# Maximum chunks of forgetting attention: between score tiles instead of between weighings

## What was changed

`scores` takes the list of chunks, and puts them ahead of its four score tiles in the way in which they stood ahead of the four weighings. The chunks beside the weighing of unit i now stand between the score tiles of unit i + 2, just ahead of that weighing, which then runs without chunks. The order of the chunks among themselves is the same. The last two units, with no later scores, keep theirs between the weighings.

```diff
-        def scores(i):
+        def scores(i, between=()):
             h, u = divmod(i, UNITS)
...
             lo = first_col(u)
             for b in range(UNIT):
+                for x in between[len(between) * b // UNIT:len(between) * (b + 1) // UNIT]:
+                    score_chunk(x)
                 j = UNIT * u + b
                 out = tile_of(i, b)
...
         for i in range(NU):
+            extra = beside[divmod(i, UNITS)]
             if i + 2 < NU:
-                scores(i + 2)
-            extra = beside[divmod(i, UNITS)]
+                scores(i + 2, extra)
+                extra = []
             for b in range(UNIT):
                 for x in extra[len(extra) * b // UNIT:len(extra) * (b + 1) // UNIT]:
                     score_chunk(x)
```

## The computation

```python
def _block_sweep(q, k, v, block_bias, scale):
    def one(args):
        i, qi = args
        logits = jnp.einsum('bhqd,bhkd->bhqk', qi, k).astype(jnp.float32) * scale
        probs = jax.nn.softmax(logits + block_bias(i), axis=-1)
        return jnp.einsum('bhqk,bhkd->bhqd', probs.astype(v.dtype), v)
...
    h = RMSNorm(x); fq, fk, fv, f_logit, q_lat, kv_lat, k_rope_raw = split(h @ w_in)
    log_f = jax.nn.log_sigmoid((f_logit + b_f).astype(jnp.float32))
    logcum = jnp.cumsum(log_f, axis=1).transpose(0, 2, 1)
    def fox_bias(i):                      # causal, and decayed by the forget gates
        return jnp.where(mask, cq[..., None] - logcum[:, :, None, :], -jnp.inf)
    o_fox = _block_sweep(q, k, v, fox_bias, 1.0 / math.sqrt(FOX_HD))
    o_mla = _block_sweep(q_mla, k_mla, v_mla, chunk_bias, ...)   # latent attention, 8 heads
    x = x + concat([o_fox, o_mla]) @ w_o
    x = x + square(relu(RMSNorm(x) @ w_ff1)) @ w_ff2, then a last RMSNorm
```

## Baseline

| | |
|---|---|
| time, median of 3 runs | 692.35 us (691.2 to 692.36) |
| span of the profiled execution, slowest core | 690.5 us |
| spans of the 8 cores | 682.9 to 690.5 us |
| TensorE busy | 660.9 us (96%) |
| TensorE weight loads busy | 577.4 us (84%) |
| VectorE busy | 495.3 us (72%) |
| ScalarE busy | 323.1 us (47%) |
| GpSimd busy | 95.3 us (14%) |
| forgetting attention, units (from the trace) | about 283 to 401 us |

### One profiled run, no edit

One profiled execution on the slowest core, in us unless ns is written; L12 is line 12 of the kernel. 1 busy time (PEld: TensorE's weight loads), 2 busy tenths in 40 slices (PEclk: granted clock), 3 DMA queues, 4 the chain that ended last, 5 costly groups with the idle time before them and its releaser, 6 DMA issues.

```text
span 690.5 us, 10904 instructions; the slowest of 8 cores (682.9 to 690.5 us)
## 1 busy us (share of the span) xinstructions
PE 660.9 (96%) x4230; PEld 577.4 (84%) x4230; DVE 495.3 (72%) x842; ACT 323.1 (47%) x509; POOL 95.3 (14%) x73
## 2 busy tenths in 40 slices
PE   4879999999999999999999999999999999999995
PEld 4878989989899898688888876768788889999993
DVE  5587989999897888566776587859766555555544
ACT  5653443744644464553344243432475444444443
POOL 2222412224214105230000011000000000000001
PEclk9999999999999999899999999999999999999998
DMA  7772623325323317645544041203547655555521
GB/s 189 212 213 84 198 66 90 99 62 146 108 63 97 124 47 159 152 97 133 113 93 109 16 153 28 95 1 93 182 126 228 210 194 189 183 183 183 184 91 61
DMA packets 71091, 87.25 MB, mean 126 GB/s; under 512 B 37368, under 2 KB 55608, under 8 KB 70392
## 3 DMA queue, kind: packets, MB, share of 16 engines
q1 hardware_dynamic: 71041, 86.57, 43.1%
HBM read 72.79 MB, written 13.80 MB: 125 GB/s over the span
## 4 chain that ended last, share of the span: by engine, by line
PE 87%; DVE 6%; DMA 4%; ACT 2%; issue 0%; SPq 0%; DVEq 0%; ACTq 0%
PE psum L236 30%; PE psum L1970 29%; PE psum L1633 5%; PE psum L1647 5%; PE psum L1358 5%; PE psum L1326 2%; DMA p_raw_rest<-w_kv 2%; PE psum L1328 2%; PE psum L1281 2%; PE psum L1273 2%; DMA p_raw_rest<-w_q 2%; PE psum L1282 2%; PE psum L734 1%; PE psum L729 1%; DVE f_part_max L1202 1%; DVE p_wk_lo L514 1%
## 5 line engine op out<-in xcount | busy, mean ns | idle before, releaser
L236 PE MATMUL psum<-k_work_hi,p_wk_hi 128*128 128x256 f32 (+1 forms) x384 | 111.2, 290 | 6.4 <-DVE p_wk_lo L514 5.9
L236 PE MATMUL psum<-k_work_hi,p_wk_lo 128*128 128x256 f32 (+1 forms) x384 | 108.2, 282 | 0.0
L236 PE MATMUL psum<-k_work_lo,p_wk_hi 128*128 128x256 f32 (+1 forms) x384 | 108.1, 281 | 0.0
L1853 DVE TENSOR_TENSOR c_w_lo<-k_w_raw,c_w_hi 128x1024 fp32r<-128x1024 f32 x48 | 58.5, 1222 | 31.0 <-ACT c_w_hi L1771 31.0
L236 PEld LDWEIGHTS psum<-k_work_hi,p_wk_hi 128*128 128x128 f32 (+1 forms) x384 | 69.7, 182 | 8.7 <-DVE p_wk_lo L514 7.3
L236 PEld LDWEIGHTS psum<-k_work_lo,p_wk_hi 128*128 128x128 f32 (+1 forms) x384 | 69.6, 181 | 0.5
L236 PEld LDWEIGHTS psum<-k_work_hi,p_wk_lo 128*128 128x128 f32 (+1 forms) x384 | 69.8, 182 | 0.0
L236 PE MATMUL psum<-k_value_hi,k_work_hi 128*128 128x512 f32 x128 | 51.4, 402 | 0.0
L236 PE MATMUL psum<-k_value_hi,k_work_lo 128*128 128x512 f32 x128 | 50.7, 396 | 0.0
L1771 ACT ACTIVATE c_w_hi<-k_w_raw 128x1024 fp32r<-128x1024 f32 x48 | 49.1, 1047 | 1.6 <-DVE k_work_raw L1566 1.1
L1970 PE MATMUL psum<-k_work_hi,c_w_hi 128*128 128x256 f32 x176 | 49.3, 280 | 0.5 <-DVE k_work_lo L1858 0.5
(11 more groups left out here) (268 smaller groups left out, 1888.8 us busy)
## 6 DMA issues: line engine op xcount, KB each, us to landing
k_w_raw<-w_ff SPq DMA_DIRECT2D x64, 512.0 KB, 4.6
k_work_raw<-x_t SPq DMA_DIRECT2D x32, 256.0 KB, 4.0
feat<-k_latt SPq DMA_DIRECT2D x32, 256.0 KB, 2.9
v_dram<-p_raw_rest SPq DMA_DIRECT2D x16, 256.0 KB, 3.3
k_w_raw<-w_o SPq DMA_DIRECT2D x8, 512.0 KB, 4.9
p_raw_rest<-w_kv SPq DMA_DIRECT2D x5, 612.0 KB, 5.9
p_wk_hi<-feat SPq DMA_DIRECT2D x4, 512.0 KB
p_wk_lo<-feat SPq DMA_DIRECT2D x4, 512.0 KB, 7.2
```

Of the source, the lines that this page charges most:

```text
L236: op = nc.tensor.matmul(out, w[i], a[j], start=start and k == 0, stop=stop and k == 2, skip_group_check=shared)
L1853: nc.vector.tensor_tensor(w_lo[i % RING], raw[:, i % RAW, :], w_hi[i % RING].bitcast(F32), ALU.subtract).then_inc(w_ready, 1)
```

## Forecast, written ahead of the run

TensorE was taken to set the pace, busy 14.75 of 15.00 us, with waits on VectorE's bank reads. Terms -0.8 + 2.7 + 0.5 + 0.6 = +3.0 us, 2 of it taken, gave 694.3 us, range 690.8 to 696.8.

## On the chip

Slower: a run takes 1.0% more time than it did.

| | before | after |
|---|---|---|
| time of the executions compared, us | 691.2 to 692.9 | 698.2 and 698.5 |
| ratio | | 1.0102 (95%: 1.0071 to 1.0133) |
| span, slowest core | 690.5 | 696.1 |
| median span of the cores, die 0 / die 1 | 686.8 / 688.5 | 691.8 / 692.1 |
| TensorE busy | 660.9 | 665.8 |

The kernel became slower by 1.0%, about 7 us; 694.3 us had been predicted, with a range up to 696.8. In some executions, whatever the kernel, the cores of one die or of both run at a lower clock (a mean granted clock near 0.95 in place of 0.99), and on the first chip of the experiments every execution of the kernel before had such cores; so the experiments are compared first by the length of a stage on each core, and whole times by the cores above 0.98.

The account below looks back on a forecast made before the run.

Parts of the forecast that it names:

- The main cause: Bursts of three chunks: the third needs the first one's bank, free 1.27 us after the first starts, but arrives at 0.90.
- Last units: Last unit of a head: third chunk arrives at 0.90 instead of 0.76 us, stall shrinks 0.14 us; six heads, -0.8 us.
- First units: First unit of a head: third chunk waits 0.37 us plus some refill, about 0.45 us in six heads, +2.7 us.
- Six chunks in the first unit of head 0: Head 0's first unit has six chunks instead of a burst of three: +0.5 us.
- Second units: Weighings of 0.3 us give way to tiles of 0.22 us; about +0.2 us where two rows are turned, three heads: +0.6 us.
- Third units: Third unit of a head: chunk spacing stays about the same, so 0 us.
- First failed step: Whole stretch where the change acts: no work removed or added, so only stalls inside the bursts of chunks can change.
- the discount: Of the summed +3.0 us only 2 is taken, as the pipeline's depth may hide part of a wait.
- The way to the other side: Tiles cover steadily: last two units' stalls (0.57, 0.27 us a head) vanish, first unit gains none: 688.5 us; chance of faster 0.17.

## Review

### Why the prediction was wrong

The prediction said slower, by 2 us, from waits on VectorE's reading of the two banks through which the chunks go. The kernel became slower by about 7 us, for two reasons: those waits, about 3 us, and waits of TensorE for the keys of a later head, 1.6 us on the median core and 3.5 us on the slowest one, which sets the time.

In what follows a first, second, third or last unit is one of the four units of a head. The lengths are medians of the 8 cores, and "heads 1 to 7" is the time of these heads' units together, 96.62 us before.

**The main cause, right in kind.** Between score tiles two chunks start 0.45 us apart, VectorE needs 0.7 us for each, and with two banks the third waits; between the weighings of a first unit they were 0.64 us apart. With the reload of the high keys left out, so that no key is waited for, the changed order costs 2.18 us in heads 1 to 7 (98.80 against 96.62 us, each the same on all cores within 0.04 us). With the reads cut in half besides, from 0.69 to 0.425 us, it costs 0.71 us against the order before with the same half reads. There a first unit fell by 0.26 us with the changed order and by 0.03 with the order before. Moving the chunks of the first units alone costs 1.92 us in heads 1 to 7 and makes the kernel 3.8 us (1.7 to 5.9) slower. The Trainium skill's page "PSUM — Partial Sum Buffer" (section "PSUM bank collisions raise a hardware error") says that TensorE must not write a bank while VectorE reads it, a second reason for this wait, beside that a new chunk would overwrite scores that are still to be read; the trace agrees in so far as a chunk starts 0.04 us after the read of its bank ends.

**The terms.** Last units -0.14 us each: measured 2.96 to 2.82, as said. First units +0.45 us each: measured +0.33. Six chunks in the first unit of head 0, +0.5 us: about +0.9 to +1.0 us, for the first two units together, between cores with 6.8 us of half clock in both kernels. Second units +0.6 us in all: measured +0.11 in three, +0.28 in three and about +0.15 in each of head 7's first two units, 1.4 us. Third units 0: measured -0.09 each. The sum was +3.0 us, and the runs give 2.2 in heads 1 to 7 and 0.9 to 1.0 less 0.2 in head 0, which is 2.8 to 3.0. That the sums agree so well is luck: the first units were put too high and the third units at nothing, the second units and head 0 too low.

**First failed step: a wait that the prediction did not have.** It said that "only the stalls inside the bursts of chunks can change": it asked who reads the chunks, and not what feeds them. The keys of head h + 2 are loaded into the slot of head h, from the moment that h's last unit is scored, and the first chunk of that head needs them. In one such place this load had 7.25 us from issue to use before and 5.10 after, 0.52 of them waiting; the landing took 4.99 us before and 4.96 after. So the cover was shortened by 7.25 - (5.10 - 0.52) = 2.7 us, since four chunks now stand ahead of its issue and three score tiles and a weighing no longer stand ahead of its use, and the slack had been 7.25 - 4.99 = 2.3 us. With the reload left out the last unit of each of heads 0 to 5 takes 2.82 us on all cores, against 2.81 to 4.01 in the changed kernel; added up, the waits cost 0.9 to 3.5 us a core. It is this step that took the time out of the range: bank waits alone, at the full 3.0 us, would have made about 695.3 us. The Trainium skill's page "DMA: Bandwidth & Descriptors" (section "Anatomy of one DMA — SWDGE (gpsimd) path") gives a transfer on that path a fixed part of some 2 us besides its bytes; this load comes from another queue, no run here shows that path, and the 4.96 us are known from the trace.

**Second failed step: the discount.** From the sum of 3.0 us one third was taken off, "as part of a wait may be hidden by the pipeline's depth". No row stood behind that, and without the key waits the runs show 2.8 to 3.0 us.

**The way to the other side.** It was put at 688.5 us, 3.9 us faster, though its own stalls, 0.57 and 0.27 us a head, make 5.0 us in six heads. That score tiles cover better than weighings was real only where the weighings are short: 0.14 us in a last unit, 0.09 in a third.

**What stays open.** On the median core bank waits (3.0 us) and key waits (1.6 us) make the 4.7 us of the stage. The measured 7 us has an interval from 4.9 to 9.2. Taking in each execution the longest of the cores with a granted clock above 0.98, the median is 688.5 us before, 692.3 with the reload left out and 696.2 in the changed kernel: 3.8 us without the keys and 3.9 more with them. The first of these is 0.8 to 1.0 us above the sum of the bank waits, and so is the median core of the whole program, 690.6 against 686.6 us. In the profile with the reload left out the stretch of half clock in head 0 was 10.2 us long on five of eight cores, with the first units alone moved on four of eight and two of eight, and before on one of eight; but in the changed kernel it was 6.8 us on all. Whether the new order makes it longer is not shown. In the profile of the changed kernel the slowest core had one more such stretch behind this stage, 1.5 us.

### What to carry to other kernels

Work that fills another engine's double buffer wants fillers as long as that engine's reading time: a chunk of 0.23 us read in 0.7 us goes between weighings of 0.41 us, and not between tiles of 0.22 us. Before an instruction is moved forward, look at both of its sides: how much slack its inputs had (from the issue of the load to its first use, less the landing; 2.3 us here, for a move that took 2.7), and who waits for its output (with the chunks of the first units alone left in their old place, the row that follows the last maximum lost its cover and made a second unit 5.12 us long in place of 3.95). Compare such changes unit by unit on every core: where no load was waited for, heads 1 to 7 together took the same time on all 8 cores within 0.07 us, while total times moved by several us.

### What was not expected of the hardware

The half read still takes 0.425 us where the whole takes 0.69: halving the elements saved 0.27 us, so about 0.16 us of each read does not go with its length. The landing of the same load differed between the cores of one execution: the keys that the last unit of head 0 waits for took 4.50 us on one core and 5.43 us on another, and that unit 3.07 and 4.01 us. Over all heads the wait for keys ranges from 0 to 1.2 us.
